# A fused two-block kernel on one core: one weight split sooner, a norm row later, other banks for a projection, shorter queries, halved last blocks, bias tables with borders

**Trace summary.** The page is one execution under the profiler, slowest core; times in us unless marked ns, Lnnn a source line. Parts: engine busy times, 40 slices in busy tenths (PEclk is TensorE's granted clock), DMA queues, the critical chain, the costliest instruction groups (busy, mean ns, idle before and its releaser), DMA issues.

```text
span 1589.4 us, 24518 instructions
## 1 busy us (share of the span) xinstructions
PE 1533.3 (96%) x10213; PEld 1311.1 (82%) x10213; DVE 878.1 (55%) x1589; ACT 637.2 (40%) x1134; POOL 48.6 (3%) x50
## 2 busy tenths in 40 slices
PE   7999999999999999999999899999999998999997
PEld 5888866778888888898988679999988987678886
DVE  4435666666635656866554554447665544554443
ACT  6242275544313344734343542223433343542333
POOL 0000010000000000020000000000110000000000
PEclk9999999999999999999999999999999999999999
DMA  7324200052333332431213002233431213013231
GB/s 257 106 58 107 66 2 28 24 148 81 105 103 84 106 105 81 104 70 54 75 33 80 28 28 80 81 100 127 80 80 54 60 48 81 14 44 116 80 120 53
DMA packets 166399, 125.13 MB, mean 79 GB/s; under 512 B 46608, under 2 KB 161296, under 8 KB 166288
## 3 DMA queue, kind: packets, MB, share of 16 engines
q1 hardware_dynamic: 166288, 123.56, 26.7%
HBM read 121.45 MB, written 2.10 MB: 78 GB/s over the span
## 4 chain that ended last, share of the span: by engine, by line
PE 87%; DVE 5%; ACT 5%; issue 2%; DMA 1%; SPq 1%; POOL 0%; DVEq 0%; ACTq 0%; POOLq 0%
PE bank L601 70%; PE bank L2802 2%; PE bank L2766 2%; PE bank L2782 2%; PE bank L3182 1%; PE bank L2669 1%; DVE w_lo L542 1%; PE bank L1641 1%; ACT w_hi L533 1%; PE bank L1583 1%; PE bank L3143 1%; ACT probs L1513 1%; PE bank L1459 1%; PE bank L3161 1%; DMA x_rows<-x 1%
## 5 line engine op out<-in xcount | busy, mean ns | idle before, releaser
L601 PE MATMUL bank<-h_hi,w_hi 128*128 128x512 f32 (+2 forms) x920 | 323.4, 371 | 12.7 <-DVE h_lo L791 7.5
L542 DVE TENSOR_TENSOR w_lo<-w_raw,w_hi 128x2048 fp32r<-128x2048 f32 (+2 forms) x116 | 238.8, 2059 | 172.9 <-ACT w_hi L533 172.3
L601 PE MATMUL bank<-h_hi,w_lo 128*128 128x512 f32 (+2 forms) x920 | 317.1, 365 | 0.0
L601 PE MATMUL bank<-h_lo,w_hi 128*128 128x512 f32 (+2 forms) x920 | 316.9, 364 | 0.0
L533 ACT ACTIVATE w_hi<-w_raw 128x2048 fp32r<-128x2048 f32 (+2 forms) x116 | 199.1, 1717 | 69.1 <-DMA w_raw<-w_in 29.9
L601 PEld LDWEIGHTS bank<-h_hi,w_hi 128*128 128x128 f32 (+1 forms) x920 | 165.4, 188 | 48.2 <-issue 18.0
L601 PEld LDWEIGHTS bank<-h_hi,w_lo 128*128 128x128 f32 (+1 forms) x920 | 165.2, 188 | 28.3
L601 PEld LDWEIGHTS bank<-h_lo,w_hi 128*128 128x128 f32 (+1 forms) x920 | 165.3, 188 | 26.8 <-issue 0.5
L601 PE MATMUL bank<-g_hi,w_hi 128*128 128x264 f32 (+1 forms) x752 | 181.2, 307 | 1.5 <-DVE z_a L2198 0.9
L601 PE MATMUL bank<-g_hi,w_lo 128*128 128x264 f32 (+1 forms) x752 | 178.7, 303 | 0.0
L601 PE MATMUL bank<-g_lo,w_hi 128*128 128x264 f32 (+1 forms) x752 | 178.6, 303 | 0.0
(11 more groups left out here) (594 smaller groups left out, 2573.5 us busy)
## 6 DMA issues: line engine op xcount, KB each, us to landing
w_raw<-w_in SPq DMA_DIRECT2D x44, 1024.0 KB, 5.2
w_raw<-w_up SPq DMA_DIRECT2D x32, 512.0 KB, 4.9
w_raw<-w_in SPq DMA_DIRECT2D x40, 256.0 KB, 4.4
w_raw<-w_down SPq DMA_DIRECT2D x8, 1024.0 KB, 5.0
w_raw<-w_out SPq DMA_DIRECT2D x8, 1024.0 KB, 5.0
w_raw<-w_out SPq DMA_DIRECT2D x8, 512.0 KB, 3.5
w_raw<-w_ple_gate SPq DMA_DIRECT2D x4, 1024.0 KB, 5.0
w_raw<-w_o_attn SPq DMA_DIRECT2D x8, 512.0 KB, 3.4
```

Source lines behind the costliest of these rows:

```text
L542: DV.e.tensor_tensor(wlo[u % RING][:, 0:n], raw[u % RING][:, 0:n], whi[u % RING][:, 0:n].bitcast(F32), ALU.subtract).then_inc(*w_low(u))
L601: ins = PE.e.matmul(out, stationary[a](k), moving[b](k)[i], start=first and n == 0, stop=last and n == 2)
```

**Timings so far.**

| what | value |
|---|---|
| three runs | 1592.32, 1592.58, 1596.58 us (median 1592.58) |
| the profiled execution's own time | 1590.77 us |
| its span, first to last instruction | 1589.4 us |
| PE busy | 1533.3 us (96%) |
| DVE busy | 878.1 us (55%) |
| ACT busy | 637.2 us (40%) |
| POOL busy | 48.6 us (3%) |
| granted clock of PE | 0.997 of full speed |

**Reference program.**

```
x = x + (silu(conv(gate)) * val) @ w_down          # gate, val = rms_norm(x) @ w_up
x = x + sigmoid(rms_norm(x) @ w_ple_gate) * (p @ w_ple_proj)
x = rms_norm(x)
for each of 2 layers:                               # h has 16 meta tokens + 512
    qa, ka, va, za, qb, kb, vb, zb, ga, gb = split(rms_norm(h) @ w_in)
    oa = full_attention(rope(norm(qa)), rope(norm(ka)), va) * silu(za)
    ob = neighbourhood_attention(qb, kb, vb, bias) * silu(zb)
    h = h + (sigmoid(ga) * (oa @ w_o_attn) + sigmoid(gb) * (ob @ w_o_na)) @ w_out
out = rms_norm(h)[:, 16:]
```

**Modification.** What it does, part by part:

1. In the stage "ln2", ACT's split of k = 5 (the FFN's first unit) stands before block 5's own work instead of behind it.
2. `pe_row("ln2")` stands between gate 1 and val 1 instead of behind val 0.
3. The projected p takes banks from a ring of its own, 0, 1, 2, 3, 6, 7, 4, 5, and the second four gate blocks wait for (0, 1) and then for (4, 5).
4. The last layer's qa and qb (and their rotations) run over 512 tokens, without the 16 meta queries.
5. The masks go: three bias tables per layer (first, inner, last), each with -1e30 outside of the window, are laid out by the host and fetched by two DMAs each. The mask table's DMAs, POOL's casts, and the mask matmuls are gone. "first" and "last" share one place, so the last is fetched after item 3 has been read.
6. The last two out blocks are done in halves of 256 tokens, in the order (6,0) (7,0) (6,1) (7,1), and the norm, the transposes, the copies and the DMAs of the first 256 tokens go out before the second. The result is written in another order of rows, which the host's reshape undoes.

```diff
 def ac_residual_steps(name, n, ...):
     for k in range(KT):
+        if k == 5 and name == "ln2":
+            ac_split()
...
-        if k % 2:
+        if k % 2 and not (k == 5 and name == "ln2"):
             ac_split()
...
 def pe_ffn():
...
         if c == 0:
             pe_sums("ln2", S)
+        elif c == 1:
+            pe_row("ln2", [row_2[:, :]])
         pe_features(H2, KT, w, [columns(P)], S, banks[1:]).then_inc(*product("val", c))
         unit_end[w[2]] = ("val", c)
-        if c == 0:
-            pe_row("ln2", [row_2[:, :]])
...
 def sp_ffn():
-    for n, name in enumerate(("na_first", "na_inner", "na_last")):
-        sp_table(name, masks[:, n, :], masks_in)
 def po_ffn():
-    PO.wait_ge(*masks_in.at("na_last"))
-    PO.e.tensor_copy(maskb[:, :, :], masks[:, :, :])
-    PO.e.tensor_copy(idb[:, :], ident[:, :])
...
-dense_g = ring(0, 1, 4, 5)
+dense_g, dense_p = ring(0, 1, 4, 5), ring(0, 1, 2, 3, 6, 7, 4, 5)
 def pe_ple():
-    if q == 2:
-        pe_take_over((0, 1, 4, 5), dense_6)
+    if q > 1:
+        pe_take_over(((0, 1), (4, 5))[q - 2], dense_p)
...
-    b = pe_bank(dense_6, "pp", k)
+    b = pe_bank(dense_p, "pp", k)
+    if k == 4:
+        PE.wait_ge(*row_made.at("ple"))
+    elif k == 5:
+        PE.wait_ge(*mean_made.at("ple"))
+    else:
+        pe_take_over((b,), dense_6)
...
-pe_features(act, KT, w, [columns(n % 2 * P)], T2, [b]).then_inc(*product("qk", l, n))
+pe_features(act, KT, w, [columns(n % 2 * P)], y.n_out, [b]).then_inc(*product("qk", l, n))
...
 def sp_gqa(l):
     sp_fetch(first_unit["mixed", l])
     SP.wait_ge(*g_valued.at(l, AH * TT - 1))
-    for cc in range(QB):
-        SP.e.dma_start(layers[l].bias[...], A["na_rel"][...]).then_inc(*na_in(l, cc))
+    sp_near(l, 0)
+    if not layers[l].last:
+        SP.wait_ge(*mq_valued.at(l))
+    sp_near(l, 1)
...
 def sp_mixed(l):
+    sp_fetch(first_unit["mixed", l] + 2)
+    SP.wait_ge(*a_taken.at(l, 3))
+    sp_near(l, 2)
     sp_fetch(first_unit["qkv", l + 1] - 2 if l == 0 else len(units))
...
 def pe_na(l, fill):
-    for view in views:
-        PE.e.matmul(view, idb[:, :], maskb[...], start=True, stop=False, ...)
     for n in range(2):
         for side in range(2):
-            ins = PE.e.matmul(views[side][:, n, :], ..., start=False, stop=True, ...)
+            ins = PE.e.matmul(views[side][:, n, :], ..., start=True, stop=True)
...
+def pe_last_blocks():
+    M = mixed_of(1)
+    w = pe_unit()
+    for h in range(2):
+        for j in range(2):
+            k = KT - 2 + j
+            b = bank_of["out", k] if h else pe_bank(dense_m[1], "out", k)
+            if h:
+                PE.wait_ge(*x_added.at("out", k, 0))
+            for kk in range(KT):
+                if h == 1 and j == 0 and kk == KT // 2:
+                    pe_out_sums(0)
+                ins = pe_terms([bank[:, b, half_cols(h)]], ..., kk, kk == 0, kk == KT - 1)
+            ins.then_inc(*product("out", k, h))
+            if h == 1 and j == 0:
+                pe_rows_out(1, range(4, 8), (0, 1))
 def pe_out():
+    pe_rows_out(0, range(4), (3,))
+    pe_out_sums(1)
+    pe_rows_out(1, range(4, 8), (2, 3))
 def ac_out():
+    ac_last_block(KT - 2, 0)      # square, then the gained copy for the transposes
+    ac_last_block(KT - 1, 0)
+    ac_last_block(KT - 2, 1)
+    ac_out_rows(0)
+    ac_last_block(KT - 1, 1)
+    ac_out_rows(1)
 def dv_out():
+    dv_last_block(KT - 2, 0)      # the addition
+    dv_sum_squares("out", KT - 3, S)
+    dv_last_block(KT - 1, 0)
+    dv_out_sum(0)
+    dv_out_mean(0)
+    dv_last_block(KT - 2, 1)
+    dv_out_sum(1)
+    dv_out_rows(0)
+    dv_last_block(KT - 1, 1)
+    dv_out_mean(1)
+    dv_out_rows(1)
```

More of the change, by code:

```diff
@@ L327, in program @@
         c += 4 * D
[L328 to L332, removed]
+        after_p = c + 4 * 3 * 2 * P
+        L_END = R_END - R_END % 64
         c = R
@@ L2216, in pe_qkv_b_steps @@
             act = h_of("norm_" + layers[l].L)
-            for keys in (qb_keys, kb_keys):
+            for keys, n in ((qb_keys, layers[l].n_out), (kb_keys, T2)):
                 for a in range(2):
-                    yield from pe_features_steps(dense_l[l], keys(l, a), T2, act)
+                    yield from pe_features_steps(dense_l[l], keys(l, a), n, act)
             for a in range(2):
@@ L3454, in pe_mixed @@
             drain(mix)
-            for k, _ in enumerate(pe_residual_steps(dense_m[l], mixed_after(l), mixed_of(l), KT, y.n_out)):
-                if y.last and k == 5:
-                    pe_rows_out(0, range(4), range(TT))
+            steps = pe_residual_steps(dense_m[l], mixed_after(l), mixed_of(l), KT, y.n_out)
+            if y.last:
+                drain(first_steps(steps, KT - 2))
+                pe_rows_out(0, range(4), (0, 1, 2))
+                pe_last_blocks()
+            drain(() if y.last else steps)
             PE.close(("mixed", l))
@@ L3503, in pe_rows_out, with pe_out_sums @@
                 for k in ks:
-                    PE.wait_ge(*gained.at(k))
+                    PE.wait_ge(*(gained.at(k) if k < KT - 2 else gained.at(k, t // 2)))
                     ins = PE.e.transpose(bank[:, b, k % 4 * P:(k % 4 + 1) * P], Y[:, k, t * P:(t + 1) * P], ident[:, :])
-                if ks[-1] % 4 == 3:
-                    ins.then_inc(*product("rows", t, f))
+                ins.then_inc(*product("rows", t, f))
+        def pe_out_sums(h):
+            PE.wait_ge(*square_sum.at("out", KT - 2, h))
+            PE.wait_ge(*squared.at("out", KT - 1, h))
+            if h:
+                PE.wait_ge(*mean_made.at("out", 0))
+            for t in (2 * h, 2 * h + 1):
+                for src in (acc, sq[1]):
+                    ins = PE.e.matmul(bank[:, 7, t:t + 1], src[:, t * P:(t + 1) * P], ones[:, 0:1], start=src is acc,
+                                      stop=src is not acc)
+            ins.then_inc(*sums_made("out", h))
@@ L3509, in ac_gained @@
         def ac_gained(k):
-            AC.e.activation(Y[:, k, :].rearrange("p (r c) -> p c r", r=ROWS), X[:, k, 0:S].rearrange("p (c r) -> p c r", r=ROWS),
-                            ACT.Copy, scale=param("fin2", k)).then_inc(*gained(k))
+            AC.e.activation(Y[:, k, :], X[:, k, 0:S], ACT.Copy, scale=param("fin2", k)).then_inc(*gained(k))
         def pe_out():
-            pe_rows_out(1, range(4, 7), range(TT - 1))
-            PE.wait_ge(*square_sum.at("out", KT - 1))
-            for r in range(ROWS):
-                at = r % 2 * GW
-                ins = PE.e.matmul(bank[at:at + GW, 7, r // 2:r // 2 + 1], acc[:, r:S:ROWS], ones[:, 0:1], start=True, stop=True)
@@ L3536, in po_out @@
         def po_out():
-            PO.wait_ge(*mean_made.at("out"))
-            PO.e.tensor_tensor(var[:, 1, 0:TT], var[:, 0, 0:TT], half[:, 0:TT], ALU.pow).then_inc(*root_made("out"))
+            for h in range(2):
+                PO.wait_ge(*mean_made.at("out", h))
+                PO.e.tensor_tensor(var[:, 1, 2 * h:2 * h + 2], var[:, 0, 2 * h:2 * h + 2], half[:, 0:2],
+                                   ALU.pow).then_inc(*root_made("out", h))
         def sp_out():
@@ L3672 @@
     rpb = f["na_rpb_2"]
-    rel = _np.zeros((2, 8, 8, DCP, 8), _np.float32)
-    for r in range(8):
-        rel[:, :, r, 8:8 + 31, :] = rpb[:, :, 7 - r:15 - r, :].transpose(0, 1, 3, 2)
+    near = {"na_first": (0, 8, 32), "na_inner": (1, 0, 32), "na_last": (3, 0, 24)}
+    for name, (b, j0, j1) in near.items():
+        rows = _np.full((2, QB, 8, 8, 32, 8), NEG, _np.float32)
+        for cc in range(QB):
+            first = min(max(QB * b + cc - NAW // 2, 0), GW - NAW) - (QB * b - 8)
+            for r in range(8):
+                rows[:, cc, r, :, first:first + NAW, :] = rpb[:, :, 7 - r:15 - r, 7 - cc + first:7 - cc + first + NAW].transpose(0, 1, 3, 2)
+        near[name] = rows[:, :, :, :, j0:j1, :].reshape(2, P, 8, 8 * (j1 - j0))
     tables = constants()
```

150 lines of the change are left out of this document (87 added, 63 removed).

**Effect.** The kernel now needs 0.52% less time.

The changed kernel takes 1585.57 us (median of six runs, 1580.62 to 1586.06) against 1592.39 for the kernel before (six runs, 1590.72 to 1596.58): a ratio of 0.9948, 95% interval 0.9933 to 0.9964, so 6.8 us less. The forecast was 1583.6, the range 1578 to 1588. The profiled execution took 1586.06 us, its span is 1584.8 (1589.4 before). Single runs of one and the same kernel lie some 5 us apart here, with the granted clock: the changed kernel's runs near 1580.7 show a mean of 0.998 to 0.999, those near 1585.6 show 0.994.

What follows compares the result with a forecast made beforehand. PE, busy for 96% of the span, was taken as the bound. Terms: -1.75 + 3.7 + 1.7 - 1.65 - 2.1 - 6.9 - 2.0 = -9.0, giving 1581.8 us for the profiled execution, 1583.6 for the median; range 1578 to 1588.

Steps and rivals of the forecast that it cites:

- The sooner split: Ahead of the FFN's first unit: PE's wait of 1.86 us at 337.73 goes, -1.75 us.
- The later row: Norm row in the FFN: PE waits ahead of the third unit for the chain behind the row, +3.7 us.
- The clock behind it: Behind the wait ahead of the third FFN unit: one stretch of 3.4 us at half rate, +1.7 us.
- Rival (a): The clock stays at full rate through the new wait ahead of the third FFN unit: 1581.9 us; chance 0.21.
- Own banks for p: Gate blocks behind projected p: PE's wait for ACT's last copy of p, until 638.95, goes, -1.65 us.
- rival (e): p's new banks only move the wait to the second two gate blocks: 1585.3 us; chance 0.04.
- Short queries: Last layer's qa and qb blocks: 512 tokens instead of 528 save 0.26 us per block, -2.1 us in all.
- Tables with borders: Neighbourhood attention: 16 pairs of mask matmuls go, 7.8 us, with 0.9 left out for waits, -6.9 us.
- rival (c): DVE and ACT bound neighbourhood attention once the masks go; only 3 of 7 us arrive: 1587.5 us; chance 0.16.
- New waits as long as the masks: Neighbourhood attention: sign that the forecast is wrong, new waits as long as the masks were.
- The last blocks by halves: Kernel's end: PE ends 1.8 us later, but the second half has four outputs to issue, not eight, -2.0 us.
- Rival (d): FFN: ACT's and DVE's round per unit becomes the bound, PE waits for 13 units, 1602 us; chance 0.03.

Runs made afterwards that it cites:

- experiment 4: The kernel before with only the sooner split and the own banks for projected p; 1588.32 us, ratio 0.9974.
- experiment 1: The changed kernel with the norm row back behind val 0, all else kept; 1579.18 us, ratio 0.9917.
- experiment 2: The kernel before with only the norm row moved between gate 1 and val 1; 1597.54 us, ratio 1.0039.
- experiment 6: The changed kernel with the last layer's query blocks over 528 tokens again; 1584.74 us.
- experiment 7: The changed kernel with the last two out blocks whole, one norm and eight outputs together, as in the kernel before; 1585.86 us.

**Why the prediction was right, and where its terms were off.**

**The sooner split**, -1.75 forecast, -1.86 measured: right, with the wait gone as it was described. But it held only together with another part. The forecast said of the masks that POOL's casts "were off PE's path already"; that was true of the kernel before, yet they were next in line behind the split's wait, and without their removal the split kept under a fifth of its gain (experiment 4). The text noted that without the masks POOL's root comes sooner still, and didn't ask what the split is worth with them.

**The later row**, +3.7 forecast, +3.59 measured: right in place, releaser and size. The arithmetic of a chain of fixed length over a shrinking cover was enough: from the row's start to the end of the subtraction it is 9.7 us again (355.68 to 365.37). Experiments 1 and 2 show it in both directions: taking the row back gives 6.4 us in the median, moving it alone costs 5.5, clock included. No run showed a reason for the move here, as PE doesn't wait for the row at its old place once the casts are gone (experiment 1).

**The clock behind it**, +1.7 forecast: mis-sized, too small. It cost 2.84 us or nothing, by execution: 6.8 us at half rate when it came, of which 1.0 lay within the wait. Rival (a), full clock through the wait at 1581.9, is what two of the changed kernel's six runs look like (1580.7, clock 0.998 and more), though no profile shows them. Two more stretches, which the forecast had nowhere, took 1.7 us in the profiled execution, nearly all of it at 1163. With the difference of the two stretches near 279 and 298 the clock took 3.0 us more than forecast. That is the larger part of the difference between the -9.0 forecast and the -4.7 of the profiled spans; the rest is work, of which the tables below fell short most. Half-clock stretches come and go in the kernel before as well, where its runs range over 6 us and the mean clock from 0.993 to 0.998; the forecast took its one profile, with a single stretch at 298, for the rule. Its reason that a wait of 1.85 us left the clock at 1.00 was one execution's too: in experiment 2's profile a stretch follows the same wait.

**Own banks for p**, -1.65 forecast, -1.97 measured: right; rival (e) fell, no wait moved to the second pair of gate blocks.

**Short queries**, -2.1 forecast, -1.8 in the ledger and 1.9 by experiment 6: right, with most of the qa gain, and some lost among the qb blocks as was allowed for.

**Tables with borders**, -6.9 forecast, -5.2 in the ledger (2.64 and 2.53): right in kind, too large by 1.7. The delays themselves were as forecast, 7.6 us by the trace against 7.8. But some 2.4 of it went into other waits, where the forecast left out 0.9. One wait for DVE's minimum in layer a grew from 0.82 us (first line, before) to 1.35 (second line), which is all that its mask had taken; in layer b the wait for ACT's copy grew from 1.01 to 1.45, as shown with the ledger. So rival (c), only 3 of 7 us, fell by its size, but its mechanism, DVE and ACT as the bound once the masks go, is there at some of the items. New waits as long as the masks were named as a sign of being wrong, and this one in layer a is one.

```profile
917.39 0.60 PE L3137 MATMUL bank<-na_mask,ident 128*128 128x512 bf16 x2 [0.82 <-DVE attn_stats_a L3296]
...
919.10 1.14 PE L3145 MATMUL bank<-kb_a,qb_a 64*128 64x256 f32 x8 [1.35 <-DVE attn_stats_a L3298]
```

**The last blocks by halves**, -2.0 forecast, -2.5 measured, confirmed by experiment 7. The four outputs of the second half are issued behind those of the first as forecast, at 1580.65, which is 1582.85 in the time of the kernel before (2.2 us more); 1582.7 was forecast, though the forecast's own terms add up to 1582.5. The root took 0.71 us over half the tokens instead of 1.02, and other steps lost that again. The further 0.5 lies in the outputs: from the first issue to the end four take 4.1 us where eight took 6.9, so 2.8 were saved, not 2.25.

**Rival (d)**, rounds of ACT and DVE as the bound of the FFN, fell: behind the one late unit no further unit waits, as the offset stays at 5.05 to 5.07 until 600.

The predicted median, 1583.6, lies 2 us under the measured one. The range held, as most terms of work were right to half a microsecond. Two terms were off by more, both to the slow side: the tables gained 1.7 us less than forecast, and the clock cost 3.0 more in the profiled execution. Two of the six runs lie near 1580.7 and four near 1585.6; that the forecast falls between the two groups is luck.

**What to carry to other kernels.**

Before work is moved later, add up the chain from it to the next thing that the bottleneck engine needs, and hold it against the work that then covers it; this one sum, 9.7 us over 6.4, gave the change's one large loss to a tenth, and showed which part to take back. When a wait is taken away, look for the one that was hidden just behind it on another queue: the split's gain needed POOL's casts gone, or behind the root. And where single runs lie 5 us apart, judge parts worth 2 us by the offsets of the same instructions in two traces, not by medians. Even there, follow the offset past the next wait before a slow stretch is charged in full: here 1.57 us of one shrank to 0.15.

**What the runs showed of the hardware that was not expected.**

The same wait of 3.46 us, in the same place between the same dense blocks, was followed by 6.8 us at half clock (0.50) in three profiles and by full clock in two. A stretch at 0.50 also came where PE is shown as busy without a gap: in the changed kernel the 3.40 us before 1163.20 are all busy at full clock, with 28 matmuls, most of them short, and then the clock is 0.50 for 3.41 us. Which of these places falls in a given execution differed between kernels that are alike up to there; what decides it was not tried and stays open. The Trainium skill (TensorE: Matmul & The Clock Gate, section "Part 1: The HAM clock gate") says that the time spent at the low clock at a kernel's start differs from run to run; the three profiles of five, of kernels that are alike around the wait, agree in kind, in the middle of a kernel. The Trainium skill's advice against long idle gaps (same page, section "Why this matters for your kernels"), which the forecast named, holds here as a price that may be asked, not as one that always is.
